# Low parts of u on GpSimd for three blocks of four, and the dots dealt anew over the first product

## The diff under test

GpSimd makes the low parts of all blocks from 20 to 119 but those with n mod 4 = 3, 75 where it had 50. The waits on low parts are computed for the new pattern. `DOTS` is dealt anew: one or two dots a step from block 18 to 119 and none in blocks 120 to 123, which had two each. The dots before block 72 are 71 as before; before block 104 they are 131 where they were 122, and before block 120 they are 160 where they were 152. The `b` dots start at block 60 instead of 47. The additions after the dots are not changed.

```diff
--- before.py
+++ after.py
@@ -102,15 +102,14 @@
 
 EXP_TRIP, TRI_TRIP = PRE_TRIPS - 3, PRE_TRIPS - 2
 NORM_AT, TAB_AT = 62, 68
-SHARED = list(range(SHARE_FROM, POST, 2))
-DOTS = [""] * POST + ["aa"] * 4 + [""] * 4
-for _n in range(POST):
-    if _n + 2 in SHARED:
-        DOTS[_n] = "aa"
-for _n in [*range(PRE - 25, PRE, 2), *range(PRE + 1, PRE + 32, 2), PRE + 4, PRE + 14, PRE + 24]:
-    DOTS[_n] += "b"
-for _n in [*range(PRE - 14, PRE, 4), *range(PRE + 32, POST)]:
-    DOTS[_n] += "a"
+GELU_TRIP = 4
+SHARED = [n for n in range(SHARE_FROM, POST) if n % 4 != 3]
+DOTS = [""] * E_BLOCKS
+for _n in range(SHARE_FROM - 2, POST):
+    DOTS[_n] = "a" * (1 + (_n % 4 == 3 if _n < NORM_AT + 4 else _n % 4 != 1 or _n % 8 == 1 and _n < POST - 8))
+for _n in range(PRE - 12, PRE + GELU_TRIP * MAIN_BODY):
+    if "".join(DOTS).count("b") < NE:
+        DOTS[_n] = DOTS[_n][:-1] + "b"
 U_DOTS = SLOTS + NE
 GATHERS = 2 * U_DOTS
 for _n in range(POST + 4, E_BLOCKS):
@@ -127,7 +126,6 @@
 
 
 DOTS_PRE = dots_before(PRE)
-GELU_TRIP = 4
 ADDS_LEFT = GATHERS - dots_before(E_BLOCKS)
 ADD_GROUPS = GROUPS - 2
 
@@ -500,22 +498,19 @@
 
             return n % 4 if n < POST else n % 2
 
-        def wait_ulo(eng, i, base, body):
+        def low_parts(n):
+
+            at_pool = min(n + 1, POOL_FIRST) + sum(m <= n for m in SHARED)
+            return (ulo_pool, at_pool) if n < POOL_FIRST or n in SHARED else (ulo_dve, n + 1 - at_pool)
+
+        def wait_ulo(eng, i, base, body, trip=1):
 
             if isinstance(i, int):
-                n = i * body + base
-                if n < POOL_FIRST:
-                    eng.wait_ge(ulo_pool, n + 1)
-                elif n < SHARE_FROM:
-                    eng.wait_ge(ulo_dve, n + 1 - POOL_FIRST)
-                elif n in SHARED:
-                    eng.wait_ge(ulo_pool, POOL_FIRST + SHARED.index(n) + 1)
-                else:
-                    eng.wait_ge(ulo_dve, n + 1 - POOL_FIRST - sum(m < n for m in SHARED))
-            elif base % 2 == 0:
-                eng.wait_ge(ulo_pool, i * (body // 2) + (POOL_FIRST + (base - SHARE_FROM) // 2 + 1))
-            else:
-                eng.wait_ge(ulo_dve, i * (body // 2) + (SHARE_FROM - POOL_FIRST + (base - SHARE_FROM - 1) // 2 + 1))
+                eng.wait_ge(*low_parts(i * body + base))
+                return
+            made, at_trip = low_parts(trip * body + base)
+            each = low_parts((trip + 1) * body + base)[1] - at_trip
+            eng.wait_ge(made, i * each + (at_trip - trip * each))
 
         def staged_at(b):
 
@@ -597,7 +592,7 @@
             def pre(i):
                 for j in range(PRE_BODY):
                     n = i * PRE_BODY + j
-                    wait_ulo(sp, i, j, PRE_BODY)
+                    wait_ulo(sp, i, j, PRE_BODY, SHARE_FROM // PRE_BODY)
                     load_u(n + 4, j)
                     if not (isinstance(n, int) and n < 2):
                         save_act(n - 2, j + 2, i * (PRE_BODY // GROUP) + (j - 2) // GROUP)
@@ -2047,7 +2042,7 @@
                     u, h2 = ((u_hi, h2_hi), (u_hi, h2_lo), (u_lo, h2_hi))[x]
                     q = j % (4, 4, lo_ring)[x]
                     if m == 2 * KD:
-                        wait_ulo(pe, i, base, body)
+                        wait_ulo(pe, i, base, body, SHARE_FROM // PRE_BODY if body == PRE_BODY else 1)
                     last = mm(o, u[:, q, k, :], h2[:, k, T1:], start=m == 0, stop=m == PER_BLOCK - 1)
                     if m == PER_BLOCK - 1:
                         last.then_inc(z_done, 1)
```

## The computation

```python
def peer(h, w_q, keys_1, keys_2, u_table, v_table):
    def block(xb):
        ...
        idx = (jnp.take_along_axis(i1, ci // K, axis=-1) * PEER_N_KEYS
               + jnp.take_along_axis(i2, ci % K, axis=-1))
        gate = jax.nn.softmax(sc.astype(jnp.float32), axis=-1)
        act = jax.nn.gelu(jnp.einsum('thed,td->the', u_table[idx], xb).astype(jnp.float32), approximate=False)
        return jnp.einsum('the,thed->td', (gate * act).astype(xb.dtype), v_table[idx])
```

## Baseline

| | |
|---|---|
| time | 1454.8 us, median of 3 (1453.12 to 1459.28) |
| profiled execution | 1449.11 us, span 1447.3 us |
| busy, share of the span | TensorE 98%, VectorE 82%, ScalarE 44%, GpSimd 54% |
| low part of u on GpSimd (L797) | x66, mean 2488 ns |
| dot on VectorE (L1616) | x128 in the row, mean 1214 ns |
| gather of a row of u (L821) | x160, mean 1202 ns |

### Profiler output for the unedited kernel

The page is one execution under the profiler, slowest core; times in us unless marked ns, Lnnn a source line. Parts: engine busy times, 40 slices in busy tenths (PEclk is TensorE's granted clock), DMA queues, the critical chain, the costliest instruction groups (busy, mean ns, idle before and its releaser), DMA issues.

```text
span 1447.3 us, 24490 instructions
## 1 busy us (share of the span) xinstructions
PE 1416.0 (98%) x8813; PEld 1356.3 (94%) x8813; DVE 1183.2 (82%) x2337; ACT 632.9 (44%) x1035; POOL 779.8 (54%) x428
## 2 busy tenths in 40 slices
PE   7999889999999999999999999799999999999998
PEld 6879668888999999999999999799999999999998
DVE  5748463288999999979999998579999899998983
ACT  4463462222433333447777776333332423323332
POOL 2524171233586677865555555257676576676620
PEclk9999999999999999999999999999999999999999
DMA  7400301321569989999999999979999999999981
GB/s 273 153 30 1 116 20 57 92 84 57 174 229 353 324 309 348 402 393 331 372 389 369 366 401 400 390 293 415 416 418 414 416 416 416 417 415 415 416 328 64
DMA packets 145549, 423.13 MB, mean 292 GB/s; under 512 B 12324, under 2 KB 70052, under 8 KB 135368
## 3 DMA queue, kind: packets, MB, share of 16 engines
q1 hardware_dynamic: 99272, 254.47, 46.5%
q0 software_dynamic: 46208, 167.81, 30.1%
HBM read 376.00 MB, written 46.20 MB: 292 GB/s over the span
## 4 chain that ended last, share of the span: by engine, by line
PE 88%; DMA 5%; DVE 4%; POOL 1%; ACT 1%; issue 1%; SPq 1%; DVEq 0%; ACTq 0%
PE banks L2051 27%; PE banks L1815 16%; PE banks L2122 11%; PE banks L2123 11%; PE banks L2124 11%; PE banks L2090 4%; DMA rows<-in_u,idx 3%; DMA gate_scratch<-stage 1%; PE banks L2030 1%; PE banks L1845 1%; DVE gate_rows L1690 1%; PE banks L1889 1%; PE banks L1947 1%; POOL u_lo L797 1%; DVE rows L1616 1%
## 5 line engine op out<-in xcount | busy, mean ns | idle before, releaser
L821 POOL DMA_INDIRECT rows<-in_v,idx x160 | 296.9, 1856 | 173.7 <-DVE x_res L1634 112.7
L2122 PE MATMUL banks<-w_hi,v_hi 128*128 128x352 f32 x1024 | 329.6, 322 | 0.0
L2123 PE MATMUL banks<-w_lo,v_hi 128*128 128x352 f32 x1024 | 329.3, 322 | 0.0
L2124 PE MATMUL banks<-w_hi,v_lo 128*128 128x352 f32 x1024 | 329.3, 322 | 0.0
L1160 ACT ACTIVATE v_hi<-v_pairs 128x1024 fp32r<-128x1024 f32 x128 | 131.4, 1052 | 286.2 <-DMA v_pairs<-in_v_pairs 286.1
L821 POOL DMA_INDIRECT rows<-in_u,idx x160 | 192.3, 1202 | 117.1 <-DVE z L1616 80.2
L797 POOL TENSOR_TENSOR u_lo<-u_raw,u_hi 128x1024 fp32r<-128x1024 f32 x66 | 164.0, 2488 | 91.0 <-ACT u_hi L1055 53.7
L2051 PE MATMUL banks<-h_lo,u_hi 128*128 128x352 f32 x1024 | 194.7, 325 | 0.0
L2123 PEld LDWEIGHTS banks<-w_lo,v_hi 128*128 128x128 f32 x1024 | 192.3, 188 | 0.0
L2122 PEld LDWEIGHTS banks<-w_hi,v_hi 128*128 128x128 f32 x1024 | 192.3, 188 | 0.0
L2124 PEld LDWEIGHTS banks<-w_hi,v_lo 128*128 128x128 f32 x1024 | 192.3, 188 | 0.0
(11 more groups left out here) (284 smaller groups left out, 2079.6 us busy)
## 6 DMA issues: line engine op xcount, KB each, us to landing
u_raw<-in_uT SPq DMA_DIRECT2D x128, 512.0 KB
v_pairs<-in_v_pairs SPq DMA_DIRECT2D x64, 1024.0 KB
gate_scratch<-stage SPq DMA_DIRECT2D x11, 2048.0 KB
gate_pairs<-gate_scratch SPq DMA_DIRECT2D x15, 1408.0 KB
act_scratch<-act_out SPq DMA_DIRECT2D x116, 176.0 KB
act_in<-act_scratch SPq DMA_DIRECT2D x29, 704.0 KB
wi_raw<-in_w_in SPq DMA_DIRECT2D x8, 1024.0 KB, 7.0
wq_raw<-in_w_q SPq DMA_DIRECT2D x8, 1024.0 KB, 5.6
```

What stands on the lines that cost most here:

```text
L821: nc.gpsimd.indirect_dma_start(ROW_KB[U_SLOT[s]][:], None, a["u"] if kind in "ab" else v_flat, bass.IndirectOffsetOnAxis(ap=at_x, axis=0)) ...
L2122: mm(y, v_hi[x][:, ds], w_hi[q][:, j, :], start=start, stop=False)
L2123: mm(y, v_hi[x][:, ds], w_lo[q][:, j, :], start=False, stop=False)
L2124: return mm(y, v_lo[x][:, ds], w_hi[q][:, j, :], start=False, stop=stop)
```

## Expected

The prediction took TensorE to set the pace in the first product, with the loss at the seam to the second. From 1454.8 us, minus 5 at the seam, plus 1 of new stalls: about 1450.5 us, range 1444 to 1461.

## On the chip

New time over old: 1.0071, so slower.

The kernel with the change takes 1461.06 us (median of 10 runs, 1456.79 to 1467.46), and the kernel before, in ten runs of its own that include those three, takes 1452.09 us. The ratio is 1.0071, 95% interval 1.0047 to 1.0095: slower by 0.7%. The profiled execution has a span of 1456.2 us where it was 1447.3.

What follows compares the result with a forecast made beforehand.

Steps and rivals of the forecast that it cites:

- The seam gives back somewhat over half of 8.3 us, about 5: At the seam to the second product, 900 to 950 us: about 5 of TensorE's 8.3 us of waits come back.
- VectorE gives up low parts and takes more dots: In the main stretch: VectorE gives up half of its low parts and takes more dots, about the same work.
- GpSimd is 93% loaded in the main stretch: Over eight main blocks, some 35.5 us: six low parts and 15 gathers make about 33 us of GpSimd work.
- 1 us of new stalls: Around blocks 66 to 71: GpSimd's load briefly passes 100%, low parts are made two blocks ahead, 1 us allowed.
- The strongest way to the other side: Main stretch: GpSimd's low parts late, 0.3 us a block over 48 blocks, 14 us, about 1464 us; no chance given.

## Review

### Why the prediction was wrong

The forecast was 1450.5 us with a range of 1444 to 1461, a slight gain; measured were 1461.06 us against 1452.09, slower by 0.71% (0.47 to 0.95%).

The main cause: two operands in SBUF. VectorE's 32 b dots read both of theirs there, and the change put 24 of them into steps in which GpSimd makes a low part of u, where it had been 3. Such a dot stands still while GpSimd makes the low part. Their median went from 1214 to 2374 ns, the 32 of them from 39.05 to 68.71 us in sum. VectorE was nearly full in the main stretch before the change (144.14 of the 150 us from 650 to 800 us). Now it delivered late the gate rows, from which TensorE builds the gates, and TensorE lost 10.9 us between the first and the last gate matmul.

Three pairs of kernels differ in nothing but the b dots' second operand, read from SBUF or from PSUM (the kernels with PSUM leave out the right values of that operand, so they are tests and no repair). The change itself went from 1461.06 to 1454.62 us. With the copies of the b dots' indices issued early it went from 1458.35 to 1449.86, and with fewer low parts on GpSimd before block 72 from 1467.97 to 1454.76. In each pair the intervals of the ratios lie apart, and TensorE's waits for gate rows (5.9, 7.1 and 6.7 us) fall to none. In the first pair the stretch from first to last gate came back to 243.8 us in the profile, where it took 243.9 before the change.

The reverse test shows a cost, but not its route. In the kernel before, 16 b dots were moved into GpSimd's steps, and it took 1463.35 us against 1452.98. Its profile has 10.2 us more in that stretch, but about 7 of them (an estimate from the block times, 5.77 us instead of 5.59) come with a slower pace of TensorE's matmuls that had begun before the first moved dot and whose cause stays open.

The Trainium skill, "SBUF — State Buffer", section "Who interferes with whom", says that a VectorE instruction with two SBUF inputs contends with a GpSimd instruction that reads SBUF, and that one with a single SBUF input outside the 2-port modes does not. The traces agree: beside the same low part the dot from SBUF took 2.52 us and the one from PSUM 1.21. The same page's section "Summary: rules for kernel authors" says that the second one to issue fully blocks until the first finishes. The dot of 2.52 us agrees, as it ended 1.08 us after the low part, nearly a whole dot; but another dot, recorded from 0.25 us into the first of three low parts in a row, stood still over all three and took 7.92 us. There the measurement decides.

Step by step:

- *The seam gives back somewhat over half of 8.3 us, about 5.* Right in direction, too small. From the last gate to the second product it took 46.5 us instead of 56.9, a gain of 10.4 us; TensorE's waits on VectorE and ScalarE there fell from 8.3 to 0.5 us, and ScalarE's waits for transfers of u, 15.3 us from 900 to 950 us before, are gone. That fits the reason given, fewer gathers beside these loads, though no run moved the gathers alone. The waits' sum undercounted the loss: the two windows from 900 to 950 us had 136 and 113 matmuls before where a full one has 159, 69 missing, or 10.8 us at 0.157 us each.
- *VectorE gives up low parts and takes more dots, which comes to about the same.* This is the step that failed. It priced each dot at the 1.21 us of a row, whatever its operand and whatever GpSimd did beside it. Before the change that held for both kinds, since 16 of the 19 b dots of the main stretch stood in steps in which VectorE made its own low part. By that price VectorE would even have had less to do in the main stretch: 12 low parts of 1.21 us fewer and 8 dots more, 4.8 us less. Measured from 650 to 900 us it was busy 244.3 us, where it was 234.8. The collisions cost it about 20 us after 650 us (21 b dots in 45.45 us, less 21 x 1.21).
- *GpSimd is 93% loaded in the main stretch, 33 us of work in the 35.5 us of eight blocks.* The work was right, the time of the blocks was not. A main block is 40 matmuls, and TensorE made 361 of them in 50 us before the change, so eight blocks take 44.3 us and the load is 75%. Measured from 650 to 800 us GpSimd was busy 106.7 us and spent 6.5 us on issue, 75% of 150. The rest it mostly waited for VectorE's dots (18.9 us) and openings (14.8 us).
- *1 us of new stalls.* This term of the sum should have been 19.3 us: 8.4 us before the first gate, and 10.9 us after it. The early part has at least two sources. One is the four small copies that bring the indices for the first gather of a b row, which now meet a GpSimd that makes three low parts of four: TensorE waited 4.29 us once, and the window from 575 to 600 us shows a mean granted clock of 0.86, so TensorE made part of that window at the lower of its two levels, 1.2 GHz, after that wait. With the b dots reading PSUM, issuing the copies ahead brought the first gate 4.6 us earlier; with the copies ahead alone nothing clear was gained (1458.35 us; the ratio's interval overlaps that of the change). The other 3.8 us were not isolated. In that stretch VectorE's own low parts, whose operands both lie in SBUF, meet GpSimd's too: with the b dots reading PSUM and the copies ahead, their median from 470 to 655 us was 2192 ns, against 1220 before the change.
- *The strongest way to the other side: GpSimd's low parts late over and over, about 1464 us.* The size was near by luck, the mechanism was not it. In the main stretch TensorE waited for gate rows of VectorE and not once for a low part of GpSimd. Giving GpSimd fewer low parts before block 72 made the kernel still slower, 1467.97 us, since VectorE, with more low parts of its own, was then late in opening blocks to it.

Without the b dots' collisions and with early copies the kernel takes 1449.86 us against 1452.98 of the kernel before in the same comparison, a ratio of 0.998 (0.9956 to 1.0005). The seam's 10.4 us stand in that profile too (46.3 us), but the early stretch takes 3.8 us of them back, and whether the rest makes the kernel faster than before the change stays open at this interval.

### What to carry to other kernels

Price an instruction of VectorE by where its operands lie and by what GpSimd does at that time, not by the mean of its line: here two SBUF operands beside a GpSimd low part doubled a dot (2.52 us for 1.21), and one operand in PSUM left it at 1.21. When a schedule interleaves the two engines, look at which kinds stand in which steps; an order that looks arbitrary may be what keeps them apart. And read a stall of a full engine by stages marked from its own instructions, since the listed waits undercount: 5.9 us of waits stand for 10.9 us lost, of which about 2 us (an estimate) are no wait at all but the slower pace of the matmuls. Check such a stage for its pace before its whole length is put down to one cause.

### What the runs showed that had not been expected

A blocked VectorE dot does not get in between GpSimd's instructions when these follow at once: one dot stood still over three low parts in a row. Timeline after:

```profile
632.58 7.08 POOL L792 TENSOR_TENSOR u_lo<-u_raw,u_hi 128x1024 fp32r<-128x1024 f32 x3
...
632.83 7.92 DVE L1611 CUSTOM_DVE_ANT_0 rows<-rows,h2x 128x1024 f32<-128x1024 f32 x1
```

The low parts end at 639.66 and the dot at 640.75 us, again 1.09 us later. The price falls mostly on VectorE: of GpSimd's low parts between 470 and 600 us the median is 2413 ns, against 2407 before the change. Some are held too, though: the longest there took 4821 ns, where before the change it was 2429. It started at 493.88 us, while VectorE worked from 492.90 us for 3.54 us on an instruction of its index search with two operands in SBUF, and ended 2.26 us after that one.

TensorE showed two paces for the same matmuls at the same granted clock of 1.00. Groups of eight with 352 columns follow each other every 1.27 us or every 1.33 us, and the slower pace lasted longest in the kernel before with 16 dots moved, from 621 to 874 us. In the kernel before, the first product ran at the faster one from 375 us on, as profiled. What sets the pace was not found.
